# Conditioning chunks deferred into the branches, and output projection and first layer norm in token chunks

## The edit

Load phase: all four early chunks of `ada_w` have a buffer of their own, so none waits for another to be used, and they and the first weights are issued ahead of the small loads of the cache's forget values, which are shared out anew among SyncE, ScalarE and GpSimd (2 sequences on ScalarE, 3 on SyncE, 3 on GpSimd, where it was 1, 2 and 5). The forget and the first query projection run together, tile by tile as the input is ready. The other eight chunks of `ada_w` are loaded and multiplied one to a turn in the first two branches.

Output projection: it runs in three column chunks of 428, 300 and 364 tokens. The centring, squares, variance and scaling of a chunk run beside the matmuls of the next, and the first feed-forward block runs by column groups, with the third group of both halves last. The squares of the first two chunks are summed on GpSimd, and the sum for the mean moves to VectorE. The last branch turn is taken out of the loop, and the split of the merged tiles begins ahead of it. Cut to its core:

```diff
+        ada2 = R("ada2", [P, KD, 512])
+        ada3 = Region(r_s, r_end - r_s)("ada3", [P, KD, 512])
         R = Region(r_a, MSZ)
-        ada = [R("ada0", [P, KD, 512]), R("ada1", [P, KD, 512])]
+        ada = [R("ada0", [P, KD, 512]), R("ada1", [P, KD, 512]), ada2, ada3]
         modrow = R("modrow", [P, 2, P])
-        ct = R("ct", [P, KD, 32])
+        S = Region(r_s + 4 * (4 * T + 16), 4 * (KD * 512 + P))
+        ada_late, modrow_late = S("ada_late", [P, KD, 512]), S("modrow_late", [P, P])
...
+        WCOL = [slice(0, 428), slice(428, 2 * CH), slice(2 * CH, T)]
+        WPROMPT = [428, 2 * CH - 428, SC]
+
+        def wo_bank(n):
+
+            at = WCOL[n // KD]
+            return GP[n % 6 // 3][:, n % 3, 0:at.stop - at.start]
...
-                if j >= 2:
-                    sp.wait_ge(s["ada_used"], j - 1)
-                sp.dma_start(ada[j % 2][:, :, :], adav[:, :, 512 * j:512 * j + 512]).then_inc(ada_in[j % 2], 16)
+                sp.dma_start(ada[j][:, :, :], adav[:, :, 512 * j:512 * j + 512]).then_inc(ada_in[j], 16)
 
             ada_chunk(0)
             ada_chunk(1)
-            sp.wait_ge(s["pt_in"], 16)
-            with sp.Fori(1, 3) as b:
-                forget_loads(sp, b, s["lfq_in"])
+            wunit(0, 0, tiles(w_in, OFF_F))
+            wunit(1, 1, tiles(w_in, OFF_Q))
             ada_chunk(2)
             ada_chunk(3)
-            wunit(0, 0, tiles(w_in, OFF_F))
-            wunit(1, 1, tiles(w_in, OFF_Q))
-
+            wunit(2, 2, tiles(w_in, OFF_K))
+            sp.wait_ge(s["c_in"], 48)
+            with sp.Fori(2, 3) as b:
+                forget_loads(sp, b, s["lfq_in"])
             sp.wait_ge(s["x_dve"], 10)
             sp.wait_ge(s["x_act"], 9)
             sp.dma_start(x_keep, xt[:, :, :]).then_inc(s["x_stored"], 16)
-            wunit(2, 2, tiles(w_in, OFF_K))
-            for j in range(4, 8):
-                ada_chunk(j)
+            with sp.Fori(3, 5) as b:
+                forget_loads(sp, b, s["lfq_in"])
             wunit(3, 0, tiles(w_in, OFF_V))
...
+                    if gate < 2:
+                        sp.wait_ge(s["ada_used"], i + (4 + 4 * gate))
+                        sp.dma_start(ada_late[:, :, :], adav[:, :, bass.ds(i * 512 + (4 + 4 * gate) * 512, 512)]).then_inc(ada_in[0], 16)
+
+            sp.wait_ge(s["sal_done"], DB)
+            sp.dma_start(ada_late[:, :, :], adav[:, :, 2048:2560]).then_inc(ada_in[0], 16)
             branch_loads(U_BRA, 0, a["w_br_attn"][0], 1)
...
+            one(U_WO)
+            one(U_WO + 1)
+            parts_to(U_WO + 2, *wo_w[2])
+            pool.wait_ge(s["bA"], 12)
+            pool.wait_ge(s["bB"], 12)
+            for k in range(3, KD):
+                parts_to(U_WO + k, *wo_w[k])
+            square_sum(0)
+            affine(0)
+            square_sum(1)
+            for u_, k in ((U_FF0, 3), (U_FF0 + 1, 0)):
+                pool.wait_ge(s["gemm_done"], 9 + 2 * KD + max(k, 3) + 1)
+                parts_to(u_, whi[u_ % RING], wlo[u_ % RING])
+            one(U_FF0 + 2)
+            affine(1)
+            pool.wait_ge(s["fg_done"], 1)
+            one(U_FF0 + 3)
+            affine(2)
...
+            for n, at in enumerate((WCOL[0], slice(WCOL[1].start, T))):
+                act.dma_start(merged[:, :, at], x_keep[:, :, at]).then_inc(s["xr_in"], 16)
+                act.wait_ge(s["xr_in"], 16 * n + 16)
+                if n == 0:
+                    nc.scalar.activation(merged[:, :, at], merged[:, :, at], ACT.Copy, scale=ALPHA).then_inc(s["xs_done"], 1)
+            for c in (1, 2):
+                nc.scalar.activation(merged[:, :, WCOL[c]], merged[:, :, WCOL[c]], ACT.Copy, scale=ALPHA).then_inc(s["xs_done"], 1)
...
+            def centre(c):
+
+                w = WCOL[c].stop - WCOL[c].start
+                dve.wait_ge(s["mean_done"], c + 1)
+                dve.wait_ge(s["wo_ev"], KD * (c + 1) if c < 2 else 5 * KD)
+                for k in range(KD):
+                    at = merged[:, k, WCOL[c]]
+                    V.tensor_tensor(at, at, mi[0][:, 0:w], ALU.subtract).then_inc(s["d_done"], 1)
...
+            for k in range(KD - 2):
+                merged_low(k, slice(0, T), k + 1)
+            dve.wait_ge(s["bA"], 12)
+            link(V.tensor_tensor(c3(part[0][:, :]), cols(GP[0]), c3(sg[0][:, :]), ALU.mult))
+            V.tensor_tensor(merged[:, KD - 2, :], merged[:, KD - 2, :], part[0][:, :], ALU.add).then_inc(s["mA"], 1)
+            merged_low(KD - 2, slice(0, T), KD - 1)
+            dve.wait_ge(s["bB"], 12)
+            for n, (c0, c1) in enumerate(((0, 2), (2, 3))):
+                at = slice(c0 * CH, c1 * CH)
+                link(V.tensor_tensor(part[1][:, at].rearrange("p (c n) -> p c n", n=CH), psB[:, c0:c1, 0:CH],
+                                     sg[1][:, at].rearrange("p (c n) -> p c n", n=CH), ALU.mult))
+                V.tensor_tensor(merged[:, KD - 1, at], merged[:, KD - 1, at], part[1][:, at], ALU.add).then_inc(s["mB"], 1)
+            for n, (c0, c1) in enumerate(((0, 2), (2, 3))):
+                merged_low(KD - 1, slice(c0 * CH, c1 * CH), KD + n)
...
             for k in range(KD):
-                dve.wait_ge(s["hhi_done"], KD + k + 1)
-                V.tensor_tensor(hlo[:, k, :], merged[:, k, :], hhi[:, k, :].bitcast(F32), ALU.subtract).then_inc(s["hlo_done"], 1)
-            link(V.memset(mean1[:, :], 1.0 / D))
-            dve.wait_ge(s["hlo_done"], 2 * KD)
+                wo_out(0, k)
+            for c in range(2):
+                for k in range(KD):
+                    wo_out(c + 1, k)
+                    if k == 1:
+                        centre(c)
+                    if k == 4:
+                        inverse_sd(c)
+                        for j in range(2):
+                            normed(c, j)
+                    if k >= 5:
+                        for j in range(2 * k - 8, 2 * k - 6):
+                            normed(c, j)
+            centre(2)
+            inverse_sd(2)
             for k in range(KD):
-                t, x = tmp[k % 2], xr[k % 2]
-                dve.wait_ge(s["gemm_done"], 9 + k + 1)
-                link(V.tensor_scalar(c3(t[:, :]), cols(GP[k % 2]), mod[:, G1 + k, 0:1], None, ALU.mult))
-                link(V.tensor_tensor(t[:, NP:TU].rearrange("p (b t) -> p b t", b=DB),
-                                     GP[k % 2][:, 2, SC:SC + NS].rearrange("p (b t) -> p b t", b=DB),
-                                     mod[:, G1 + k, 1:NCOND, None].to_broadcast([P, DB, DS]), ALU.mult))
-                dve.wait_ge(s[f"xr{k % 2}_in"], 16 * (k // 2 + 1))
-                V.scalar_tensor_tensor(out=merged[:, k, :], in0=x[:, :], scalar=ALPHA, in1=t[:, :], op0=ALU.mult,
-                                       op1=ALU.add).then_inc(s["wo_ev"], 1)
-
-            dve.wait_ge(s["mean_done"], 1)
-            for k in range(KD):
-                V.tensor_tensor(c3(merged[:, k, :]), c3(merged[:, k, :]), cols(psA), ALU.subtract).then_inc(s["d_done"], 1)
-
-            dve.wait_ge(s["d_done"], KD)
-            dve.wait_ge(s["sd_done"], 1)
-            link(V.reciprocal(rstd[:, :], rstd[:, :]))
-
-            def h2_low(k):
-                dve.wait_ge(s["hhi_done"], 2 * KD + k + 1)
-                V.tensor_tensor(hlo[:, k, :], tmp[k % 2][:, :], hhi[:, k, :].bitcast(F32), ALU.subtract).then_inc(s["hlo_done"], 1)
-
-            for k in range(KD):
-                V.tensor_tensor(merged[:, k, :], merged[:, k, :], rstd[:, :], ALU.mult).then_inc(s["xn_done"], 1)
-                dve.wait_ge(s["xn_done"], k + 1)
-                if k >= 2:
-                    dve.wait_ge(s["hlo_done"], 2 * KD + k - 1)
-                modulate(k, merged[:, k, :], tmp[k % 2][:, :], SH2, SC2).then_inc(s["hs_done"], 1)
-                if k:
-                    h2_low(k - 1)
-            h2_low(KD - 1)
-            dve.wait_ge(s["xa_done"], KD)
+                normed(2, k)
...
-            gemm(0, psA, all_k, done=s["gemm_done"], ready=(s["hlo_done"], 0))
-
-            pe.wait_ge(s["lfp_in"], 16 * (DB - 3) * NPG)
-            pe.wait_ge(s["lfq_in"], 16 * 3 * NPG)
+            unit(U_QKV)
             pe.wait_ge(s["x_dve"], 9)
             pe.wait_ge(s["x_act"], 9)
-            for j in range(2):
-                for g in range(4 * j, 4 * j + 4):
-                    m = tr(psB[0:NS, j, (g % 4) * P:(g % 4 + 1) * P], lfpast[:, g, :, :].rearrange("p b h -> p (b h)"), ident[:, :])
-                m.then_inc(s["lfp_tr"], 1)
-            ada_mm(4)
-            ada_mm(5)
-
-            def lf_transposes():
+            for k in range(KD):
+                pe.wait_ge(s["hlo_done"], k + 1)
+                for slot, ps, done in ((U_F, psB, "gemm_done"), (U_QKV, psA, "q_done")):
+                    for c in range(3):
+                        at, o = slice(c * CH, (c + 1) * CH), ps[:, c, 0:CH]
+                        m = mm(o, whi[slot][:, k, :], hhi[:, k, at], start=k == 0, stop=False)
+                        if k == 0 and c == 0:
```

(176 more changed lines are left out.)

338 lines of the change are left out of this document (189 added, 149 removed).

## The computation

```python
def decoder_layer(x, c, ...):
    mod = (silu(c) @ ada_w + ada_b)[:, None, :]            # 1024 x 6144
    sh1, sc1, g1, sh2, sc2, g2 = split(mod, 6)
    mix, st = token_mixers(x * (1 + sc1) + sh1, ...)       # z = h @ w_in; attention, conv, pool
    #   out = (gate0 * (att @ w_br_attn) + gate1 * (conv @ w_br_conv) + gate2 * (pool @ w_br_pool)) @ w_o
    x = layer_norm(ALPHA * x + g1 * mix, ln1_g, ln1_b)
    h2 = x * (1 + sc2) + sh2
    a, b = split(h2 @ w_gate_up, 2)
    x = layer_norm(ALPHA * x + g2 * ((silu(a) * b) @ w_down), ln2_g, ln2_b)
```

## Baseline

| | before |
|---|---|
| time, median of 3 runs | 2310.9 us (2310.64 to 2313.34) |
| the profiled execution, its own time | 2310.69 us |
| its span | 2309.0 us |
| TensorE matmul busy | 2106.8 us (91%) |
| VectorE busy | 798.3 us (35%) |
| GpSimd busy | 627.3 us (27%) |
| ScalarE busy | 367.6 us (16%) |
| share of TensorE in the chain that ended last | 83% |
| HBM read | 149.03 MB |

### Profiler output for the unedited kernel

One profiled execution on the slowest core, in us unless ns is written; L12 is line 12 of the kernel. 1 busy time (PEld: TensorE's weight loads), 2 busy tenths in 40 slices (PEclk: granted clock), 3 DMA queues, 4 the chain that ended last, 5 costly groups with the idle time before them and its releaser, 6 DMA issues.

```text
span 2309.0 us, 32811 instructions
## 1 busy us (share of the span) xinstructions
PE 2106.8 (91%) x13074; PEld 1986.3 (86%) x13074; DVE 798.3 (35%) x1328; ACT 367.6 (16%) x645; POOL 627.3 (27%) x474
## 2 busy tenths in 40 slices
PE   3899999867689999999979999699999999999996
PEld 3788888644469999999979999499999999999996
DVE  1525445533210023212532154714342243422426
ACT  1424344321110000000110100500000000000003
POOL 4220210041222222222222234042222222222233
PEclk8899999688889999999989999799999999999998
DMA  7861112045621111111111122011111111111112
GB/s 246 298 197 47 38 47 75 1 156 180 208 78 46 46 37 46 37 46 45 34 38 46 39 92 66 10 46 46 45 39 43 45 45 45 45 37 45 46 37 78
DMA packets 172992, 164.06 MB, mean 71 GB/s; under 512 B 13438, under 2 KB 136786, under 8 KB 172779
## 3 DMA queue, kind: packets, MB, share of 16 engines
q1 hardware_dynamic: 152155, 132.47, 18.6%
q0 software_dynamic: 6656, 17.08, 2.3%
q10 hardware_dynamic: 14104, 13.43, 1.8%
HBM read 149.03 MB, written 14.03 MB: 71 GB/s over the span
## 4 chain that ended last, share of the span: by engine, by line
PE 83%; DVE 7%; SPq 3%; issue 2%; DMA 2%; ACT 2%; POOLq 0%; POOL 0%; ACTq 0%; DVEq 0%
PE psA L1537 11%; PE psA L1543 11%; PE psA L1541 11%; PE psB L1543 10%; PE psB L1541 10%; PE psB L1537 10%; PE psB L1635 2%; PE psB L1638 2%; PE psB L1639 2%; DMA kpage<-in_cache_k 2%; PE ps L1777 1%; PE psB L1809 1%; PE ps L1702 1%; PE psA L1719 1%; PE psA L1720 1%
## 5 line engine op out<-in xcount | busy, mean ns | idle before, releaser
L597 POOL CAST whi<-raw 128x1024 fp32r<-128x1024 f32 x139 | 147.4, 1060 | 1289.2 <-PE psA L1537 607.0
L598 POOL TENSOR_TENSOR wlo<-raw,whi 128x1024 fp32r<-128x1024 f32 x139 | 336.8, 2423 | 11.2
L1537 PE MATMUL psA<-hhi,whi 128*128 128x364 f32 x1176 | 267.4, 337 | 47.1 <-DVE hlo L1403 20.2
L1541 PE MATMUL psA<-hlo,whi 128*128 128x364 f32 x1176 | 264.7, 334 | 0.0
L1543 PE MATMUL psA<-hhi,wlo 128*128 128x364 f32 x1176 | 264.2, 334 | 0.0
L1537 PEld LDWEIGHTS psA<-hhi,whi 128*128 128x128 f32 x1176 | 208.5, 193 | 53.6 <-issue 39.8
L1543 PE MATMUL psB<-hhi,wlo 128*128 128x364 f32 x1056 | 233.3, 329 | 0.0
L1541 PE MATMUL psB<-hlo,whi 128*128 128x364 f32 x1056 | 233.2, 329 | 0.0
L1537 PE MATMUL psB<-hhi,whi 128*128 128x364 f32 x1056 | 232.2, 328 | 0.0
L1543 PEld LDWEIGHTS psA<-hhi,wlo 128*128 128x128 f32 x1176 | 208.8, 192 | 0.0
L1541 PEld LDWEIGHTS psA<-hlo,whi 128*128 128x128 f32 x1176 | 208.7, 192 | 0.0
(11 more groups left out here) (328 smaller groups left out, 3312.2 us busy)
## 6 DMA issues: line engine op xcount, KB each, us to landing
raw<-in_w_in SPq DMA_DIRECT2D x53, 512.0 KB, 3.9
ada<-in_ada_w SPq DMA_DIRECT2D x12, 2048.0 KB, 13.8
raw<-in_w_gate_up SPq DMA_DIRECT2D x44, 512.0 KB, 3.8
kpage<-in_cache_k SPq DMA_DIRECT2D x64, 256.0 KB, 3.6
vpage<-in_cache_v POOLq DMA_DIRECT2D x64, 256.0 KB, 4.0
raw<-in_w_down SPq DMA_DIRECT2D x22, 512.0 KB, 3.7
x_keep<-xt SPq DMA_DIRECT2D x1, 4368.0 KB, 18.0
xr<-x_keep ACTq DMA_DIRECT2D x8, 546.0 KB, 4.9
```

The costliest lines, as they stand in the source:

```text
L597: link(nc.gpsimd.tensor_copy(whi[slot][:, 0:n, :], raw[slot][:, 0:n, :]))
L598: nc.gpsimd.tensor_tensor(wlo[slot][:, 0:n, :], raw[slot][:, 0:n, :], whi[slot][:, 0:n, :].bitcast(F32), ALU.subtract).then_inc(s["w_split ...
L1537: m = mm(ps[:, c, 0:CH], whi[slot][:, b, :], hi[:, k, c * CH:(c + 1) * CH], start=first, stop=False)
L1541: mm(ps[:, c, 0:CH], whi[slot][:, b, :], lo[:, k, c * CH:(c + 1) * CH], start=False, stop=False)
```

## On the chip

Faster: a run takes 1.4% less time than it did.

The changed kernel takes 2278.9 us (median of 4 runs, 2276.4 to 2283.0); the kernel before, run beside it, takes 2310.8 us. The ratio is 0.9862, interval 0.9843 to 0.9881, so the change is faster by about 32 us. The forecast was 2251 us. The profiled run took 2276.4 us, with a span of 2274.8 us.

What follows compares the result with a forecast made beforehand. TensorE was taken to set the end nearly everywhere, except in the load phase and first layer norm. From 2311 us, 16 us for the load phase and 44 for the norm came off, giving 2251 us, range 2232 to 2268.

Steps and rivals of the forecast that it cites:

- The load phase: Start of the kernel: earlier `ada_w` chunks and the query projection run during waits, less deferred chunks' cost, net 16 us gained.
- `ada_w` landing sooner: Load phase: third and fourth early chunks, with own buffers and issued ahead of the forget loads, land some 11 us sooner.
- the query projection: Load phase: run while TensorE waits for the split input, it hides most of an 11.6 us block; 8 us counted.
- the deferred work: Branches: eight deferred `ada_w` chunks cost the same 15 us there, and about 3 for added transposes and waits.
- the norm's term: First layer norm: 40 us gained by running it beside matmuls, 4 more from the earlier split; net 44 us.
- The start of `w_o`: Output projection's start: 4 us gained since the split of the merged tiles starts ahead of the last branch turn.
- From the end of `w_o` on: Third chunk's norm estimated at 28 us, against 15.5 us of feed-forward matmuls on the first two column groups; 40 us gained.
- The forecast's way to end slower: VectorE over 5 us a tile sets `w_o`'s pace, 2 MB chunks delay branch weights: about 2325 us; chance of slower 0.03.

## Review

### Why the prediction was wrong

The measured gain is 32 us; 60 were forecast (2251 us against 2278.9). The main cause of the gain is that the first layer norm no longer stands alone between `w_o` and the feed-forward matmuls: with the output projection and the norm in token chunks alone the kernel took 2290.2 us against 2309.4, 19 to 21 us of the 32. The load phase alone gave 9 to 11 (2300.0 us against 2311.0). The two parts add up within their uncertainty. The main cause of the miss is that the norm's part fell short of its forecast: GpSimd's splits of the `w_o` weights came as a burst on top of VectorE's splits of the merged tiles, and holding them back alone gave 10.6 us in the traces.

**The load phase** was forecast at 16 us net, and the traces show 15.7, but the parts of the sum missed by some 2.5 us each and cancelled, which is luck. Forecast were 19 us of gain beside the chunks taken out: 11 from `ada_w` landing sooner and 8 from the query projection run while TensorE waits for the input's split tiles. The last early chunk landed 9.3 us sooner (46.8 against 56.1). TensorE's first forget matmuls came 10.5 us sooner (55.9 against 66.4), since before they waited longest for GpSimd's split of their weights, not for the input. By the end of attention the lead was 31.3 us (633.2 against 664.5), 14.8 of it the eight deferred chunks, so 16.5 us are left for the two steps; the query projection's share was not measured by itself. In the branches the deferred work took 15.6 us back, where 18 were forecast, and the last branch ended 15.7 us sooner (1318.2 against 1333.9). What moves from one busy stretch of TensorE to another brings nothing. The median over ten runs of this part alone gave 11 us, 5 less than forecast, together with a mean granted clock that varied from 0.949 to 0.959; why it varies more was not tried.

**The step that failed** is the size of the norm's term: 44 us were forecast, the profiled runs show 18.5. Worked out from the two traces, with "lost" for time beyond TensorE's own `w_o` matmuls at full pace:

| | forecast | measured |
|---|---|---|
| lost at the start of `w_o` | 4 less | 8.0 more (14.4 against 6.4) |
| from the end of `w_o` to the end of the first feed-forward block | 40 less | 33.0 less (40.9 against 73.9) |
| within the rest of `w_o` | none | 5.2 more |
| behind it | none | 1.2 more (800.2 against 799.0) |

The start is lost time up to the first block that TensorE does at full pace: before, from 1333.9 us to 1352.3 with 12.0 us of matmuls in it (the forecast read 11.6 for such a block); after, from 1318.2 to 1341.9 with two tiles of 4.7. `w_o` ends at 1436.1 us before and at 1433.7 after, both halves of the first feed-forward block at 1510.0 and 1474.6.

**The start of `w_o`.** The forecast was 4 us of gain, since the split of the merged tiles starts ahead of the last branch turn. It became the largest single miss, 12 us. The change gives the later blocks of `w_o` buffers of their own, so GpSimd, which splits each weight block into its high and low part, no longer waits for TensorE to begin a block before it splits the next; it splits six blocks almost back to back, from 1309.9 to 1341.0 us. That is just when VectorE evicts the last branch and subtracts to split the merged tiles, and TensorE needs a part of all eight of them for its first output tile. VectorE's subtractions for the eight tiles took 20.5 us in all, where they took 12.8 before, and VectorE needed 29.3 us from the first to the last. TensorE idled for 10.5 us, and of its first matmuls many ran at the lower clock (granted 0.60 and 0.66 of full speed in the two stretches after the waits), which makes up the other 3.9 of the 14.4 us. With GpSimd's splits held back until VectorE was done, and nothing else changed, the subtractions took 11.6 us, VectorE needed 18.0 us from the first to the last, TensorE idled for 3.3 us and kept its full clock, so that it lost 3.6 us at the start instead of 14.4, and the stretch up to the first feed-forward product became 10.6 us shorter; the kernel took 2270.5 us. With VectorE's order changed instead, evictions ahead of half of the subtractions, it took 2279.4 us, the same as the changed kernel. So it is the two engines' contention, not the order. Arriving weights are not the cause either: VectorE's addition of two SBUF operands took 2.12 us while the DMA engines were used to 0.09, and later a sum of 428 columns took 0.60 us with them at 1.03 as with them at 0.00.

The Trainium skill, "SBUF — State Buffer", section "SBUF: two separate sides", states that VectorE and GpSimd share a pair of ports as "an exclusive lock, not a bandwidth split", taken by VectorE's instructions with two SBUF inputs against a GpSimd instruction that reads SBUF. The trace agrees: the subtraction that started 0.2 us after one of GpSimd ended 1.2 us after it, at 3.34 us, while an instruction with one operand in PSUM kept its 1.28 us. The prediction did say that GpSimd would slow VectorE, but only beside the evictions and the norm, and it put no time on it in its sum; it named the burst nowhere.

**From the end of `w_o` on.** The forecast had 28 us from the end of `w_o` to the last split tile; 34.0 were measured (1433.7 to 1467.7). The eight variance matmuls of the third token chunk stand in TensorE's order in three parts between groups of feed-forward matmuls, so the square root had to wait until 1452.0 us and VectorE idled for 8.0. With the eight in one batch the 34.0 us became 30.3, and 2.2 us more came back behind them, since TensorE kept its full clock over the last feed-forward matmuls, where it had been granted 0.55 and 0.76 of it. That is 5.9 of the 7.0 us that this term missed by; the kernel took 2269.5 us. The forecast also took 15.5 us of feed-forward matmuls on the first two column groups to lie behind the 60 us of the norm before; of the 24 us of all three groups only 13.6 did (1496.4 to 1510.0), as most of the first half ran tile by tile inside the gap.

The two edits account for 16.5 of the 25.5 us that the norm's term was too large by. They were tried one at a time, not together. The rest is read from the traces and was not tried. Within `w_o` the mean and variance matmuls of the first two chunks now stand among TensorE's busy work, some 4 us, with a wait of 1.6 us for GpSimd's sum of squares; the forecast had them hidden for nothing, though TensorE is the engine that bounds there. What the 1.2 us behind the first feed-forward block are stays open.

The forecast's way to end slower, that `w_o` would run at VectorE's pace and weights come late in the branches, did not come about: between 1342 and 1434 us TensorE was busy for 90.4 of 92 us, with VectorE at 53.5, and from 640 to 1100 us, in the branches, for 451 of 460.

### What to carry to other kernels

More buffers free an engine that fed the critical one, and the question is then what it does with its freedom: here GpSimd's work, spread out by the ring of weight buffers before, came as a burst on top of VectorE's most urgent 18 us, and of the 10.8 us that this cost TensorE a third was clock, not waiting. When a stage is cut into chunks to hide it, look at the one chunk that can't be hidden and at the in-order queue that carries its last link; the fillers in between must not stand ahead of it. And count work moved from one stretch in which the bounding engine is busy to another as nothing, in both directions.

### What the runs showed of the hardware

- Contention between VectorE and GpSimd is felt on both sides. A GpSimd cast of 128x1024 took 1.04 us in most cases with the splits held back and up to 2.11 in the burst of the changed kernel, its subtraction 2.40 and up to 3.34; VectorE's subtraction of 128x1092 took 1.28 us at least and up to 3.49.
- Short waits cost TensorE its clock as well: after three waits of under 0.8 us each between 1461 and 1466 us the changed kernel was granted 0.55 of full speed from 1465 to 1470 us; with the variance matmuls in one batch these waits were gone and it was granted 1.00.
- SyncE, which only issues transfers, was held for 7.1, 7.4 and 6.0 us by single issues between 7.5 and 28 us, while the DMA engines were used to 1.05 and more, as the chain of the changed kernel shows:

```profile
7.50 7.11 SPq L430
14.65 7.42 SPq L405
22.11 5.95 SPq L405
```

  Line 430 loads a chunk of `ada_w`, line 405 a weight block. What stands behind such a transfer in SyncE's order is issued late too: the fourth chunk of `ada_w` was issued only at 31.8 us.
- The same program's time follows its mean granted clock from run to run in the main: in the load part alone 2293.5 us at 0.958 and 2307.8 at 0.949, though 2298.7 at 0.959.
